# A layer's gate turned to rows once, stored to DRAM and loaded back repeated, in place of broadcasting transpositions

**Trace summary.** The page is one execution under the profiler, slowest core; times in us unless marked ns, Lnnn a source line. Parts: engine busy times, 40 slices in busy tenths (PEclk is TensorE's granted clock), DMA queues, the critical chain, the costliest instruction groups (busy, mean ns, idle before and its releaser), DMA issues. The chain is left out here.

```text
span 1501.4 us, 22196 instructions
## 1 busy us (share of the span) xinstructions
PE 1425.7 (95%) x8365; PEld 1174.2 (78%) x8365; DVE 1114.3 (74%) x1688; ACT 691.0 (46%) x1211; POOL 307.4 (20%) x374
## 2 busy tenths in 40 slices
PE   3899999999999999999899999999999999999987
PEld 2787888888877889876578787787788788888865
DVE  0699999999985477867757655556338999999896
ACT  1555555455553353545644332223334655655552
POOL 0044344443441011001001000000001333334330
PEclk9899999999999999999999999999999999999999
DMA  9245644556442412324332436335331344334432
GB/s 349 63 142 169 196 133 128 163 168 197 143 139 98 138 49 73 125 75 151 113 126 79 153 108 203 133 112 184 104 114 29 116 126 128 113 113 136 137 122 112
DMA packets 132555, 197.36 MB, mean 131 GB/s; under 512 B 9696, under 2 KB 102496, under 8 KB 132448
## 3 DMA queue, kind: packets, MB, share of 16 engines
q1 hardware_dynamic: 121616, 163.08, 33.8%
q0 software_dynamic: 9296, 30.19, 7.5%
q10 hardware_dynamic: 1536, 2.67, 0.5%
HBM read 194.59 MB, written 1.31 MB: 130 GB/s over the span
## 5 line engine op out<-in xcount | busy, mean ns | idle before, releaser
L455 PE MATMUL ps<-h_hi,w_hi 128*128 128x512 f32 (+2 forms) x1088 | 411.4, 378 | 8.6 <-issue 5.5
L457 PE MATMUL ps<-h_hi,w_lo 128*128 128x512 f32 (+2 forms) x1088 | 398.0, 366 | 0.0
L456 PE MATMUL ps<-h_lo,w_hi 128*128 128x512 f32 (+2 forms) x1088 | 397.7, 366 | 0.0
L424 DVE TENSOR_TENSOR w_lo<-raw,w_hi 128x1024 fp32r<-128x1024 f32 (+1 forms) x203 | 249.4, 1245 | 143.3 <-ACT w_hi L415 142.3
L415 ACT ACTIVATE w_hi<-raw 128x1024 fp32r<-128x1024 f32 (+1 forms) x203 | 206.7, 1051 | 151.3 <-PE ps L457 112.4
L455 PEld LDWEIGHTS ps<-h_hi,w_hi 128*128 128x128 f32 (+1 forms) x1088 | 204.9, 188 | 51.4 <-issue 13.6
L457 PEld LDWEIGHTS ps<-h_hi,w_lo 128*128 128x128 f32 (+1 forms) x1088 | 204.9, 188 | 33.7
L456 PEld LDWEIGHTS ps<-h_lo,w_hi 128*128 128x128 f32 (+1 forms) x1088 | 205.2, 189 | 30.9
L928 DVE SCALAR_TENSOR_TENSOR xc<-ps,gp,xc 128x508 f32<-128x508 f32 (+1 forms) x224 | 161.4, 724 | 13.7 <-ACT xc L767 10.8
L457 PE MATMUL ps<-w_hi,ylo 128*128 128x512 f32 x376 | 149.2, 397 | 0.0
L1197 POOL DMA_DIRECT2D cum_b<-cum_scratch x96 | 71.8, 754 | 260.5 <-PE ps L635 173.6
(11 more groups left out here) (262 smaller groups left out, 2517.2 us busy)
## 6 DMA issues: line engine op xcount, KB each, us to landing
raw<-in_mod_w SPq DMA_DIRECT2D x80, 512.0 KB, 4.6
raw<-in_ssm_w_in SPq DMA_DIRECT2D x64, 512.0 KB, 5.9
cum_b<-cum_scratch POOLq DMA_DIRECT2D x96, 256.0 KB, 6.1
raw<-in_ssm_w_in SPq DMA_DIRECT2D x66, 256.0 KB, 4.0
raw<-in_ssm_w_out SPq DMA_DIRECT2D x32, 512.0 KB, 4.6
raw<-in_pool_w_in SPq DMA_DIRECT2D x32, 512.0 KB, 4.8
raw<-in_attn_w_in SPq DMA_DIRECT2D x20, 512.0 KB, 3.9
raw<-in_pool_w_out SPq DMA_DIRECT2D x16, 512.0 KB, 4.2
```

The source lines that it names most:

```text
L424: dve.tensor_tensor(lo, w_shaped(key, raw[:, r % RS, :], width), hi.bitcast(F32), ALU.subtract).then_inc(lo_done, 1)
L455: pe.matmul(o, hi_s, hi_m, start=first, stop=False)
L456: pe.matmul(o, hi_s, lo_m, start=False, stop=False)
L457: return pe.matmul(o, lo_s, hi_m, start=False, stop=last)
```

**Old kernel.**

| | before |
|---|---|
| time, median of 3 runs | 1503.06 us (1502.33 to 1504.72) |
| profiled execution, its own time and its span | 1502.61 us, 1501.4 us |
| TensorE busy | 1425.7 us, 95% |
| VectorE busy | 1114.3 us, 74% |
| ScalarE busy | 691.0 us, 46% |
| GpSimd busy | 307.4 us, 20% |
| DMA moved | 197.36 MB, 131 GB/s |
| of it GpSimd's queue (queue 0) | 30.19 MB, 7.5% of the time of 16 DMA engines |

**Computes.**

```python
shift_x, scale_x, gate_x = jnp.split((sc @ mod_w[i] + mod_b[i])[:, None, :], 3, axis=-1)
shift_c, scale_c, gate_c = jnp.split(scc @ mod_w[i] + mod_b[i], 3, axis=-1)
hx = x * (1.0 + scale_x) + shift_x
hc = ctx * (1.0 + scale_c) + shift_c
out_x, out_c = mixer(hx, hc)          # mamba, attention, pooling, mamba
x = _layer_norm(DEEPNORM_ALPHA * x + gate_x * out_x, ln_g[i], ln_b[i])
if compute_ctx:                       # not in the last layer
    ctx = _layer_norm(DEEPNORM_ALPHA * ctx + gate_c * out_c, ln_g[i], ln_b[i])
```

**Patch.** The gate of a layer is 8 groups of 128 features for two streams, 16 columns of `mod_col`. One transposition turns these to 16 rows of 128 in one bank (7 in the state-space layers, 5 in attention, 7 in pooling); ScalarE copies them to `gate_rows` and issues a store to DRAM. GpSimd then issues one load for each stream that reads the eight rows and repeats them on all 128 partitions, 512 KB written for each, seven in all. In layers 0 and 3 the transposition stands in step 4 of the group loop, in layers 1 and 2 at the layer's begin. GpSimd's loads stand after its work of the layer, ahead of the loads of the norm's parameters; in layers 1 and 2 that work is short. The norm waits for the loads in place of the copies, and the waits of `stage_a(3)` and of the attention's last slots for the gate go. The waits for the rows of `cum_b` use one set of semaphores for both state-space layers.

```diff
@@ -60,6 +60,7 @@
     since = sb("since", [128, 128])
     ones = sb("ones", [128, 128])
     c_col = sb("c_col", [128, KT, 32])
+    gate_rows = sb("gate_rows", [2 * KT, 128])
     small = sb("small", [128, 64])
     stats = sb("stats", [128, NT, 2, 6])
     mv = sb("mv", [128, NT, 2])
@@ -129,6 +130,7 @@
     ps = ctx.enter_context(nc.psum_tensor("ps", [128, 8, 512], F32))
     bank = [ps[:, b, :] for b in range(8)]
     pair = [ps[:, 2 * n:2 * n + 2, :].rearrange("p b n -> p (b n)") for n in range(4)]
+    gate_dram = nc.dram_tensor("gate_scratch", (DEEP, 2 * KT, 128), F32, kind="Internal").ap()
     cum_dram = nc.dram_tensor("cum_scratch", (2 * HEADS, TOK), F32, kind="Internal").ap()
 
     raw_full = [sem(f"raw_full{q}") for q in range(RS)]
@@ -324,17 +326,18 @@
     SSD_DVE = ("dt_d cbm_d tap_d seg_d w_d m_d h_d y_d g0_d ylo_d")
     SSD_POOL = ("xw_g dx_g wa_g sq_g")
 
-    NORM_COUNTS = {"gate_p": 4, "gate_a": 4, "ln_loaded": 32, "u_d": 5, "xhat_d": 1, "rms_d": 1, "rms_g": 1,
+    NORM_COUNTS = {"gate_p": 1, "gate_a": 1, "gate_stored": 16, "gate_loaded": 32, "ln_loaded": 32, "u_d": 5, "xhat_d": 1, "rms_d": 1, "rms_g": 1,
                    "ab_d": 4, "stat_g": 1, "turn_p": 2, "hf_a": 2, "hhi_a": 1, "hlo_d": 1, "resid_d": 2}
     PER_TILE = ("u_d", "xhat_d", "stat_g", "turn_p", "hf_a", "hhi_a", "hlo_d", "resid_d")
     HEAD_COUNTS = {"turn_p": 8, "hf_a": 4, "hhi_a": 4, "hlo_d": 4, "ab_d": 2}
     norm_sems = {n: sem(n) for n in NORM_COUNTS}
+    cum_loaded = [sem(f"cum_loaded{c}") for c in range(NT)]
     lay = []
     for L in range(depth):
         s = {}
         if L % 3 == 0:
             names = " ".join((SSD_PE, SSD_ACT, SSD_DVE, SSD_POOL)).split()
-            s["cum_loaded"] = {c: sem(f"cum_loaded{L}_{c}") for c in out_tiles(L)}
+            s["cum_loaded"] = cum_loaded
             s["cum_stored"] = sem(f"cum_stored{L}")
             s["dtpar_loaded"] = sem(f"dtpar_loaded{L}")
         elif L % 3 == 1:
@@ -571,6 +574,9 @@
     def c_of(g):
         return xcc[:, :] if g % 2 else xc[:, 3, :]
 
+
+    GATE_STEP = 4
+
     def ssd_project(pe, L, i, k):
         s = lay[L]
         t0 = SEG if last_layer(L) and k >= 3 else 0
@@ -652,6 +658,8 @@
 
         s = lay[L]
         pe.wait_ge(s["cbm_d"], 2 * g + 2)
+        if g + 1 == GATE_STEP:
+            pe.wait_ge(s["gate_a"], s["base"]["gate_a"] + 1)
         pe_intra(pe, L, g, 0, 7)
         pe.wait_ge(s["h_d"], 5 * g + 3)
         pe_inter(pe, L, g, 4, (0, 0, 1), (1, 0, 0))
@@ -691,6 +701,9 @@
             if has_ssd:
                 pe_states(pe, L, g, 0)
                 pe_states(pe, L, g, 1)
+            if i == GATE_STEP:
+                pe.wait_ge(s["cbm_d"], 2 * g + 2)
+                pe_gate(pe, L)
             ssd_project(pe, L, i, 3)
             if has_ssd:
                 pe_states(pe, L, g, 2)
@@ -883,6 +896,8 @@
         first_tap(2)
         if i >= 2:
             squares(i - 2)
+        if i == GATE_STEP:
+            act_gate(act, L)
         if has_ssd:
             exps(range(nc))
         first_tap(3)
@@ -938,7 +953,7 @@
 
         def offset(n):
             c = first + n
-            dve.wait_ge(s["cum_loaded"][c], 32 * g + 32)
+            dve.wait_ge(s["cum_loaded"][c], 32 * (GRP * (L // 3) + g) + 32)
             e = cum_b[:, c, :, :, :].rearrange("p d h n -> p (d h) n")
             T["seg_d"].inc(dve.tensor_tensor(e, e, by_head(sg[:, g, 8 * c:8 * c + 8], (128, 8, 128)), ALU.subtract))
 
@@ -1537,8 +1552,6 @@
                 pe.wait_ge(s["z_a"], 2 * GRP)
             else:
                 pe.wait_ge(s["g0_d"], 2 * GRP)
-        if n == 3:
-            pe.wait_ge(s["gate_a"], s["base"]["gate_a"] + gates(L))
         for c in cs:
             out_chunk(pe, L, n, c)
 
@@ -1612,29 +1625,32 @@
             dve_ylo(dve, L, c)
         dve_early(dve, L, (2,))
 
-    def gates(L):
-        return 2 if last_layer(L) else 4
-
-    def pe_gate(pe, L, which=None):
+
+    GATE_BANK = (7, 5, 7)
+
+    def pe_gate(pe, L):
 
         s = lay[L]
         pe.wait_ge(mod_done, mods_until(L))
-        for n in which or range(gates(L)):
-            st, half = (n // 2 if gates(L) == 4 else 1), n % 2
-            if n >= 2:
-                pe.wait_ge(s["gate_a"], s["base"]["gate_a"] + half + 1)
-            for k in range(4):
-                g = mod_col[:, L % 2, 2 * KT + 4 * half + k, st:st + 1].broadcast_to((128, 128))
-                last = pe.transpose(bank[6 + half][:, 128 * k:128 * k + 128], g, ident[:, :])
-            last.then_inc(s["gate_p"], 1)
-
-    def act_gate(act, L, which=None):
-        s = lay[L]
-        for n in which or range(gates(L)):
-            st = n // 2 if gates(L) == 4 else 1
-            act.wait_ge(s["gate_p"], s["base"]["gate_p"] + n + 1)
-            act.activation(gate_b[:, st, 512 * (n % 2):512 * (n % 2) + 512], bank[6 + n % 2],
-                           ACT.Copy).then_inc(s["gate_a"], 1)
+        pe.transpose(bank[GATE_BANK[L % 3]][0:2 * KT, 0:128], mod_col[:, L % 2, 2 * KT:3 * KT, :].rearrange("p k s -> p (k s)"),
+                     ident[:, :]).then_inc(s["gate_p"], 1)
+
+    def act_gate(act, L):
+        s = lay[L]
+        act.wait_ge(s["gate_p"], s["base"]["gate_p"] + 1)
+        if L:
+            act.wait_ge(s["gate_stored"], s["base"]["gate_stored"])
+        act.activation(gate_rows[:, :], bank[GATE_BANK[L % 3]][0:2 * KT, 0:128], ACT.Copy).then_inc(s["gate_a"], 1)
+        act.wait_ge(s["gate_a"], s["base"]["gate_a"] + 1)
+        act.dma_start(gate_dram[L], gate_rows[:, :]).then_inc(s["gate_stored"], 16)
+
+    def pool_gate_load(pool, L):
+
+        s = lay[L]
+        pool.wait_ge(s["gate_stored"], s["base"]["gate_stored"] + 16)
+        for st in (1,) if last_layer(L) else (0, 1):
+            src = gate_dram[L].rearrange("(k s) n -> s k n", s=2)[st].partition_broadcast(128)
+            pool.dma_start(gate_b[:, st, :].rearrange("p (k n) -> p k n", n=128), src).then_inc(s["gate_loaded"], 16)
 
     def pool_ln_load(pool, L):
         s = lay[L]
@@ -1774,7 +1790,7 @@
             dve_ab(dve, s, L + 1)
         if L % 3 == 0:
             dve.wait_ge(s["rms_g"], s["base"]["rms_g"] + 1)
-        dve.wait_ge(s["gate_a"], s["base"]["gate_a"] + gates(L))
+        dve.wait_ge(s["gate_loaded"], s["base"]["gate_loaded"] + (16 if last_layer(L) else 32))
         if L:
             resid_ready(dve, L - 1)
         else:
@@ -2029,14 +2045,9 @@
                     pe.wait_ge(mod_turned, mods_until(L + 1, g + 1))
                 turn(g + 1, r)
             if g == 3:
-                if slot == 1:
-                    pe.wait_ge(s["gs_d"], 8)
-                    pe_gate(pe, L, (0, 1))
-                if slot == 3:
-                    pe_gate(pe, L, (2, 3))
                 if slot >= 5 and slot % 2:
                     if slot == 5:
-                        pe.wait_ge(s["gate_a"], s["base"]["gate_a"] + gates(L))
+                        pe.wait_ge(s["gs_d"], 8)
                     out_chunk(pe, L, 3, (slot - 5) // 2)
             if more:
 
@@ -2170,8 +2184,6 @@
                     probs_turned(n - 1)
                 if g < 2 and m == 1:
                     read_half(g + 3, 1)
-                if g == 3 and m < 2:
-                    act_gate(act, L, (2 * m, 2 * m + 1))
                 for r in range(3):
                     if g < 3 and m == TURN_SLOTS[g][r] // 2:
                         turned(g + 1, r)
@@ -2389,6 +2402,8 @@
                         pe.wait_ge(s["mix_d"], 4 * g)
                     n = pool_sum_at(g, t)
                     pe_mod_units(pe, L + 1, n, layer_units(L + 1)[6 * g + 2 * t:6 * g + 2 * t + 2], POOL_SUM_BANK[n])
+            if not g:
+                pe.wait_ge(s["gate_a"], s["base"]["gate_a"] + 1)
             pe.wait_ge(s["phi_a"], 4 * g + 4)
             pe.wait_ge(s["plo_d"], 4 * g + 4)
             if more:
@@ -2411,7 +2426,6 @@
         pe.wait_ge(s["zs_a"], 16)
         stage_a(pe, L, 2)
         pe.wait_ge(s["mix_d"], 16)
-        pe_gate(pe, L)
         stage_a(pe, L, 3)
         pe_out(pe, L)
 
@@ -2453,7 +2468,6 @@
             act_split(act, L, "out", c, 0)
         for c in range(4, 12):
             act_yhi(act, L, c)
-        act_gate(act, L)
         for c in range(4, 12):
             act_split(act, L, "out", c, 0)
         act_out(act, L, 12)
@@ -2590,6 +2604,9 @@
                 attn_pool(pool, L)
             else:
                 pool_pool(pool, L)
+            if L:
+                resid_ready(pool, L - 1)
+            pool_gate_load(pool, L)
             pool_ln_load(pool, L)
             pool_norm(pool, L)
 
```

**Estimate beforehand.** Where the change acts, TensorE or a chain through ScalarE's copy of the gate was taken to bound the kernel. Savings of 9.6 us less new work of 1.2 and 0.9 us gave net 7.5 us: 1495.5 us, range 1491.5 to 1500.

**After the run.** The kernel needs nearly the same time, 0.42% less.

| | before | after |
|---|---|---|
| time, median | 1503.21 us (1502.33 to 1504.72, 4 runs) | 1495.46 us (1494.42 to 1496.95, 4 runs) |
| ratio, 95% interval | | 0.9958 (0.9944 to 0.9972) |
| profiled execution, its own time and its span | 1502.61 us, 1501.4 us | 1496.32 us, 1495.1 us |

The account below looks back on a forecast made before the run.

Parts of the forecast that it names:

- the new work: Four transpositions, small copies and stores cost 1.2 us; ScalarE's wait in step 4 and layers 1 and 2's loads, 0.9 us.
- The main cause: At the ends of layers 0 and 2, transpositions and copies on the path go, saving 3.2 us and 3.0 us.
- Layer 1: TensorE not full; two pairs of ScalarE's copies delaying the high parts VectorE waits for go, counted as 2.0 us saved.
- Layer 3: Eight transpositions go, 0.9 us, and ScalarE comes free earlier before the late weights, 0.5 us: 1.4 us saved.
- The way to the other side: Weights wait for seven repeated loads, 13.7 us of all DMA engines: 6 us lost, 1509 us; chance of slower 0.05.

**Why the prediction was right in its sum, and where its steps missed.**

The forecast was 1495.5 us in a range of 1491.5 to 1500, faster with chance 0.87; 1495.46 us was measured. The sum held because two errors stood against each other: layers 1 and 3 gave nothing of their 3.4 us, and the new work cost about two fifths of the 2.1 us that were allowed. With both put right the sum would have been 5.4 us in place of 7.5. By the ratio the gain is 6.3 us (4.2 to 8.4), so that the forecast came within 0.04 us is luck. Below, the lead is how far ahead of the kernel before the same VectorE instruction begins, in one trace of each kernel; it also moves by 0.3 to 2.2 us where the change does nothing, at the program's start.

**The main cause: right, and of the right size.** The kernel is faster because the ends of layers 0 and 2 became 3.2 us shorter each. The forecast put 6.2 us on the ends of layers 0 and 2, where 16 transpositions and the waits for ScalarE's copies stood alone on TensorE's path. With the change in these two layers alone the kernel ran at a ratio of 0.9959 to the kernel before (0.9946 to 0.9972), against 0.9958 for the whole change: they carry the whole outcome. With 16 idle transpositions put back at both places, but no copies, the kernel took 1499.26 us against 1501.56 us before, and the lead grew by 1.5 us at each place: about 3.4 us were TensorE's own work, 3.0 us its waits. A count of TensorE's instructions alone would have missed nearly half.

**Layer 1: wrong.** The forecast counted 2.0 us, since two pairs of ScalarE's copies held up the high parts that VectorE waited for, while TensorE was not full. The copies' part happened: both pairs of high parts began 1.0 us sooner (VectorE's first wait fell from 1.65 to 0.68 us). What the forecast put at nothing is TensorE. Behind the second pair it works without a gap, and the 1.0 us gained there is lost again even where its clock stays at 1.00 (lead 5.31 to 4.33 us with idle transpositions put back). And it also lost the transpositions that filled its slots between two waits. In all four traces with layer 1 changed and nothing put back, its granted clock fell to between 0.57 and 0.59 there (means of stretches of 4 us), mostly the 1.2 GHz level, and in the whole change 16 small products took 1.93 us in place of 1.07. With only 16 idle transpositions put back in those slots the clock stayed at 1.00 and 1.6 us came back in the trace; the time was 1493.87 us, at a ratio of 0.9946 (0.9933 to 0.9959), below the whole change by 1.8 us though the intervals overlap, and no different from the 1494.06 us of the change in layers 0, 2 and 3 alone. In the three traces with layer 1's old form, the kernel before among them, this stretch was at 1.00 too.

The Trainium skill, "TensorE: Matmul & The Clock Gate", section "What's actually happening", says that a monitor sets this clock by how busy TensorE has been recently; the traces agree in that TensorE was busy for 2.58 of the 4 us ahead of the fall, and for 3.61 with the transpositions put back. The Trainium skill, "TensorE: Matmul & The Clock Gate", section "Part 4: PE-mode transpose", says that matmuls in the transpose mode do not count as busy work in the same way; whether these products with the identity run in that mode, no trace here shows. Putting them back went with a clock of 1.00 in place of 0.59.

Another fall of the clock, behind an idle stretch of 2.8 us some 13 us earlier, took 1.3 us of the lead in the trace of the whole change. It came in all five kernels with layer 1's new form, and in one of three with the old. So it does not need the change; whether the change makes it likelier, and why it comes in some traces and not in others, stays open.

**Layer 3: wrong.** The forecast counted 1.4 us, 0.9 for eight transpositions and 0.5 for ScalarE, which would come free earlier, and took the repeated load here to be off the path. With layers 1 and 3 changed alone the kernel took 1502.26 us against 1501.56 us, a ratio of 1.0007 (0.9998 to 1.0016). ScalarE did come free (before, it waited 5.33 us for the transpositions), and then waited 6.22 us for the output weights, so the last splits began no earlier against the rest of the program; TensorE gained 0.8 us at the gate's place and lost them 6 us later, waiting 0.8 us for a low part of a weight. With layer 3's repeated load left out ScalarE's wait was 1.1 us shorter, TensorE's wait for that low part was gone, and over the last 40 us the lead grew by 0.8 us, where it grew by 0.1 with the load. So in the traces the load takes back about what the missing transpositions give. The times (1495.43 us without the load, a ratio of 0.9958 for both) do not show it; an effect of 0.8 us is below what they resolve. The Trainium skill, "Trainium Kernel Development and Optimization", section "Key Constraints", says that transfers issued from different engines' queues run on the same 16 DMA engines and interleave; the 1.1 us agree. What holds the weights for the rest was not tried: the norm's two repeated loads stand there in every kernel.

**The new work: overestimated.** The forecast allowed 2.1 us for transpositions, copies, stores and loads. In step 4 of layer 3 ScalarE's copy and its wait for it delay the exponentials (timeline of ScalarE after the change):

```profile
1301.77 0.25 ACT L1643 ACTIVATE gate_rows<-ps 16x128 f32<-16x128 f32 x1
...
1302.39 1.28 ACT L819 ACT_TABLE_LOAD   x1 [0.37 <-ACT gate_rows L1643]
```

That cost 0.5 us of lead, which lasted, in each of the six kernels with layer 3's new form; behind the transposition of layer 0, and at the begin of layers 1 and 2, the lead fell by 0.1 us each. Some 0.8 us in all, so about 1.3 us too much were allowed, which hid part of the 3.4 us that layers 1 and 3 did not give. The forecast also set the loads of layers 1 and 2 at the layers' begin, beside the weights; GpSimd issued them only at 695 and 910 us, 142 and 87 us after the store, and in the 30 us behind them the lead did not fall.

**The way to the other side** (13.7 us of DMA work falling on stretches that wait for weights, 1509 us) did not come, but for the 0.8 us or so of layer 3's load: the loads took 5.3 us in the median from issue to landing, well ahead of the norm, and behind those of layers 1 and 2 the lead did not fall.

**What to carry to other kernels.**

Price a removed instruction by the gap that closes on the path, waits for copies and banks with it: here 6.4 us where the instructions alone took 3.4. Where the engine is not full, its instructions may be what keeps its clock up; look at the granted clock of that stretch after taking work away, and try idle work in the gap. An engine set free earlier gains only what its next wait leaves, and a wait made shorter gains nothing where another engine sets the pace.

**What was not expected of the hardware.**

Idle work on TensorE made a kernel no slower and one stretch of its trace 1.6 us shorter: between two waits of layer 1 the granted clock was 0.59 without 16 useless transpositions and 1.00 with them. A repeated load of 512 KB from eight rows of 128 landed in 4.9 to 8.6 us (median 5.3 us), with about 0.9 us of GpSimd's time to issue it.
